# Summing the modulation columns by one pass per column, with two reorderings, in an eight-core hybrid encoder block

## The chip, the cores and the metric

The kernel runs on the 8 cores of one Trainium2 chip. Every core runs the same program on data of its own: core n computes rows 128n to 128n+127 of the output. The metric is the time of the slowest core in microseconds (us). The engines are TensorE (PE; its weight loads are listed as PEld), VectorE (DVE), ScalarE (ACT), GpSimd (POOL) and SyncE (SP), which here only issues transfers.

## The reference

One layer of a streaming encoder on x (1, 1024, 1024) and one conditioning vector c (1, 1024), all float32. What bears on the change, with the rest cut:

```python
mod = (c @ ada_w[l] + ada_b[l])[:, None, :]
shift_mix, scale_mix, gate_mix, shift_mlp, scale_mlp, gate_mlp = jnp.split(mod, 6, axis=-1)
h = rms_norm(x, norm_mix_g[l]) * (1.0 + scale_mix) + shift_mix
(da_q, da_k, da_v, sw_q, sw_k, sw_v,
 ssm_z, ssm_xbc, ssm_dt, gate_logits) = _split(h @ w_in[l], IN_SPLITS)
o_a = differential_attention(da_q, da_k, da_v, lam, da_subln_g[l], lam_init)
o_b = sliding_window_attention(sw_q, sw_k, sw_v, sw_sinks[l])
o_c = mamba2_ssd(ssm_z, ssm_xbc, ssm_dt, ssm_conv_w[l], ...)
merged = g_a * (o_a @ w_a) + g_b * (o_b @ w_b) + g_c * (o_c @ w_c)
x = x + gate_mix * (merged @ w_out[l])
h = rms_norm(x, norm_mlp_g[l]) * (1.0 + scale_mlp) + shift_mlp
x = x + gate_mlp * (jnp.square(jax.nn.relu(h @ w_mlp1[l])) @ w_mlp2[l])
return rms_norm(x, final_norm_g)
```

ada_w is 1024 x 6144. Its first 2048 columns give shift_mix and scale_mix, which the first projection needs; the other 4096 columns give 32 tiles of 128 values that are needed only after the mixers.

## The kernel before, in words

**Products.** Every large product is made of three passes. A weight unit of 128 x 1024 is split into a rounded part w_hi (on ACT, line 984) and the rest w_lo (on POOL, line 413, or on DVE, line 1365); the activations are held as h_hi and h_lo. PE sums hi·hi, hi·lo and lo·hi. `columns_job` (line 432) gives 128 output columns by all 1024 tokens from one unit in 48 matmuls; `rows_job` (line 451) gives 128 tokens by 512 columns from four units in 24. `JOB_UNITS` (line 50) fixes the order of the jobs and so of the units in the weight stream. Two PSUM buffers serve the jobs in turn. There are 5 slots for split parts, and 4 for raw units in the first stage.

**Queues.** Each engine's program is written out by hand, and semaphores tie them together. SP issues nearly all loads in one order: the load of unit n waits until the low part of unit n-4 is made (line 389).

**Start.** SP loads 4 tiles of x, the parameters and an identity, 4 more tiles of x, weight unit 0, then 16 mixing pieces (512 KB each, 8 buffers) with unit 1 and small tables between them (lines 364 to 377). ACT squares the x tiles, DVE adds them, PE sums over partitions (line 523), ACT and DVE make 1/rms, and PE spreads it (line 536). Then for each of 8 channel tiles k: PE multiplies two mixing pieces with c (`mix_rows`, line 503) and turns the result into columns (`mix_turn`, line 515); DVE forms the gain (lines 1432 and 1435), scales x (line 1444), ACT adds the shift and rounds (line 1040), DVE makes the low part (`h_low`, line 1451); PE then runs tile k of conv0, and tile k-2 of conv1. Unit 0's low part, `lo(0)`, is made by DVE at line 1393, before the reciprocal; its high part by ACT at line 1030.

**Modulation columns.** The other 4096 columns of ada_w arrive as 8 sums (`ADA_SUMS`) of 4 pieces (128 x 1024, 512 KB): in a piece, partition p holds rows p and 128+p of 256 rows, 512 columns each. For each piece DVE multiplies each half with a per-partition scalar of c and adds it to the running sum (lines 1407, 1410, 1413: two instructions of 512 columns each, with a semaphore between them). After 4 pieces PE sums the 512 columns over the partitions by 4 one-column products against ones (`ada_columns`, line 488). The pieces rotate through 4 ring slots: a slot is loaded again when its piece has been read, and the last slot of a sum only when PE has made its columns (line 352). `ADA_AFTER` says after which job's DVE work how many pieces are summed (2 to 4); SP issues them among the weights (line 399).

**Convolutions.** After a conv job DVE masks the edges (line 1472), ACT applies one tap (line 1070), DVE three more (line 1476), PE transposes (`turn`, line 557), ACT applies silu, DVE weighs by the decay (`dt_x`, line 1490), and PE adds to the state (`state`, line 572). The order on PE near the end of this stage is: conv8, ada_rest(3), state(5), conv9, ada_rest(4), turn(8), swq (4 units), turn(9), swkv, state(6), q, state(7), ada_rest(5).

Of the kernel before, what the change touches and what calls it, by code (L numbers as in the profile page):

```python
# [20 lines left out]
ALU = mybir.AluOpType  # L21
# [31 lines left out]
                ("C", ["C0", "C1"]), ("conv8", ["conv8"]), ("conv9", ["conv9"]),  # L53
                ("swq", [f"swq{i}" for i in range(4)]), ("swkv", ["swkv0", "swkv1"]), ("q", [f"q{i}" for i in range(4)])]
# [47 lines left out]
ADA_SUMS = [(s, h) for s in range(2, 6) for h in range(2)]  # L102

ADA_PIECES = 4
# [62 lines left out]
def build(nc, x_in, x_own_in, mix_in, ada_in, w_in, dt_in, par_in, con_in, da_tab, sw_tab, lam_in, fin_in, out):  # L167
    with ExitStack() as ctx:
# [73 lines left out]
        mod_columns = ms[:, 2 * P:2 * P + MODS]  # L242
# [4 lines left out]
        partial_sums = [maps[:, 2], gates[:, 2]]  # L247
        w_dt = ybuf[:, HALF:HALF + 2 * KT * HEADS].rearrange("p (k h) -> p k h", k=KT)
# [5 lines left out]
        for name in """par_in id_in con_in lam_in wdt_in x_in0 x_in1 x_in2 x_in3 x_in4 x_in5 x_in6 x_in7  # L254
            mix_in0 mix_in1 mix_in2 mix_in3 mix_in4 mix_in5 mix_in6 mix_in7 raw_in0 raw_in1 raw_in2 raw_in3
            raw_in4 raw_in5 raw_in6 raw_in7 raw_in8 raw_in9
            ada_in0 ada_in1 ada_in2 ada_in3 sw_tab_in da_tab_in x_own_in fin_in out_saved
            hi_ready lo_pool lo_dve unit_done v_done turn_done acc_free0 acc_free1
            dve_own ready lam_dots lam_exps sq_ready sq_used sq_sum sq_fed root_ready root_inverted root_spread x_scaled root_loaded
            ada_step ada_sum ada_cols mix_fed mix_rows mix_cols mix_taken mix_gain h_hi_ready h_low dt_summed dt_shift_taken dt_saved  # L260
# [13 lines left out]
        ring_loads, mix_loads = len(ADA_SUMS) * ADA_PIECES // ADA_RING, MIX_PIECES // MIX_BUFFERS  # L274
# [10 lines left out]
        def bias_loaded(h):  # L285

            return (ada_s[1], 16 * (len(ADA_SUMS) * ADA_PIECES // ADA_RING + h // 2 + 1)) if h % 2 else (S["da_tab_in"], 16 * (h // 2) + 16)

# [50 lines left out]
        def _(sp):  # L339
# [6 lines left out]
            def ada_piece(p):  # L346

                slot = p % ADA_RING
                if p < ADA_RING:
                    sp.wait_ge(S["mix_fed"], MIX_PIECES - ADA_RING + p + 1)  # L350
                elif slot == ADA_PIECES - 1:
                    sp.wait_ge(S["ada_cols"], p // ADA_PIECES)
                else:
                    sp.wait_ge(S["ada_step"], p - ADA_RING + 2)
                sp.dma_start(ring[:, slot, :], ada_in[p]).then_inc(ada_s[slot], 16)
# [28 lines left out]
            for n in range(RAW, N_UNITS):  # L384

                if raw_before(n) in WHOLE:
                    sp.wait_ge(S["unit_done"], raw_before(n) + 1)
                elif raw_before(n) is not None:
                    sp.wait_ge(*lo_ready(raw_before(n)))
                else:  # L390

                    sp.wait_ge(*((S["scored"], 2), (S["scored"], 4), (S["scored"], 6), (S["ada_cols"], len(ADA_SUMS)),
                                 (S["ada_cols"], len(ADA_SUMS)), (S["pv_done"], 2), (S["da_turned"], 2), (S["da_turned"], 3),
                                 (S["merged"], 2), (S["merged"], 2))[RAW_SLOT[n] - RAW])
# [27 lines left out]
        def _(pe):  # L422
# [9 lines left out]
            def columns_job(name, where, moving_ready=None, ks=range(KT)):  # L432
# [3 lines left out]
                for i, n in enumerate(UNITS_OF[name]):  # L436
                    split_ready(n)
                    at, start, stop = where(i)
                    pieces = [(c, min(c + HALF, stop)) for c in range(start, stop, HALF)]
                    for k in ks:  # L440
# [3 lines left out]
                        for t, (wt, h) in enumerate(((w_hi, h_hi), (w_hi, h_lo), (w_lo, h_hi))):  # L444
# [37 lines left out]

            def ada_columns(n, dst):

                pe.wait_ge(S["ada_sum"], ADA_PIECES * (n + 1))
                for j in range(4):
                    at = HALF + j * P
                    mm = pe.matmul(dst[:, j:j + 1], ring[:, ADA_RING - 1, at:at + P], ones[:, 0:1], start=True, stop=True)
                mm.then_inc(S["ada_cols"], 1)

            def ada_rest(n):
                section, half = ADA_SUMS[n]
                at = section * KT + half * 4
                ada_columns(n, mod_columns[:, at:at + 4])
# [53 lines left out]
            def window_ready(k):  # L548
                pe.wait_ge(S["h_low"], 2 * k + 2)
# [51 lines left out]
            for k in range(KT):  # L601
                if k == KT - 1:
                    dt_part(0)
                columns_job("conv0", whole, window_ready, range(k, k + 1))
# [36 lines left out]
            ada_rest(0)  # L641
# [6 lines left out]
            ada_rest(1)  # L648
# [5 lines left out]
            ada_rest(2)  # L654
# [93 lines left out]
            ada_rest(6)  # L748
# [109 lines left out]
            ada_rest(7)  # L858
# [117 lines left out]
        def _(act):  # L976
# [161 lines left out]
            tap(9)  # L1138
            silu(8)
# [5 lines left out]
            take("swq", qda[:], HALF, ACT.Copy)  # L1145
            silu(9)
            hi_to("swkv")
# [207 lines left out]
        def _(dve):  # L1355
# [37 lines left out]
            lo(0)  # L1393
# [6 lines left out]
            summed = [0]  # L1400

            def ada_sum(piece, loaded, i, before, start=0):

                first, second = piece[:, 0:HALF], piece[:, HALF:T]
                dve.wait_ge(*loaded)
                if i == start:
                    ts(first, first, c_sb[:, 2 * i:2 * i + 1], None, ALU.mult).then_inc(S["ada_step"], 1)
                else:
                    dve.wait_ge(S["ada_sum"], summed[0])
                    stt(out=first, in0=first, scalar=c_sb[:, 2 * i:2 * i + 1], in1=before[:, HALF:T],  # L1410
                        op0=ALU.mult, op1=ALU.add).then_inc(S["ada_step"], 1)
                dve.wait_ge(S["ada_step"], summed[0] + 1)
                stt(out=second, in0=second, scalar=c_sb[:, 2 * i + 1:2 * i + 2], in1=first, op0=ALU.mult, op1=ALU.add  # L1413
                    ).then_inc(S["ada_sum"], 1)
                summed[0] += 1
# [257 lines left out]
            dve.wait_ge(S["ada_cols"], len(ADA_SUMS))  # L1673
            tt(mod[:, 2 * KT:MODS], mod_columns[:, 2 * KT:MODS], par[:, C_ADAB + 2 * KT:C_ADAB + MODS], ALU.add
# [346 lines left out]
```

## Time and profile before

| what | us |
|---|---|
| median of 2 runs | 542.88 (532.03 to 553.74) |
| the profiled execution's own time | 532.07 |
| its span (slowest core, core 4) | 530.2 |
| spans of all cores | 526.1 to 530.2 |
| PE busy in the span | 497.7 (94%) |
| DVE / ACT / POOL busy | 386.2 / 284.9 / 91.4 |

The span runs from the first to the last instruction of the slowest core. A busy share is an average over stages; what an engine waited for is read per stage. An idle time in brackets stands before the instruction that it delays, with what ended it.

### The profile page before, as it was taken

The page shows a single profiled execution, that of the slowest core. Times are in us where ns is not written, and L with a number is a line of the kernel's source. Part 1 is how long each engine was busy: PE and PEld are TensorE (multiplying, and loading weights), DVE is VectorE, ACT ScalarE, POOL GpSimd, SP SyncE. Part 2 cuts the span into 40 slices and gives each one's busy share as a digit, 9 for nine tenths or more (in the row PEclk, how much of TensorE's full clock was granted, in tenths as well). Part 3 has the DMA queues.
Part 4 walks back from the last instruction along what each step waited for, and adds up shares of the span by engine and source line. Part 5 has one row for each costly group of instructions (what it writes and reads, how often), then busy time and mean ns, then how long its engine had stood idle before and what let it go on. Part 6 is the DMA issues. An engine that isn't in the chain of part 4 may idle for free.

```text
span 530.2 us, 7192 instructions; the slowest of 8 cores (526.1 to 530.2 us)
## 1 busy us (share of the span) xinstructions
PE 497.7 (94%) x2782; PEld 406.4 (77%) x2782; DVE 386.2 (73%) x467; ACT 284.9 (54%) x385; POOL 91.4 (17%) x39
## 2 busy tenths in 40 slices
PE   0899999999999998999999999999999989999994
PEld 0867678888879887888888888776885768888883
DVE  2387568787987758728569534566887789999984
ACT  4453553723323216546425447456972788888773
POOL 0000523560824215301303003200000000000000
PEclk9999999999999999999999999999999999999998
DMA  8999833367553356436764503619769999999991
GB/s 235 318 335 299 265 101 120 117 192 248 189 208 121 119 196 203 159 119 200 249 235 165 184 35 125 199 40 319 266 225 310 308 338 342 308 336 342 326 306 42
DMA packets 32288, 115.85 MB, mean 219 GB/s; under 512 B 3584, under 2 KB 4224, under 8 KB 32128
## 3 DMA queue, kind: packets, MB, share of 16 engines
q1 hardware_dynamic: 31248, 112.00, 64.2%
q10 hardware_dynamic: 1008, 3.41, 1.9%
q8 instruction: 22, 0.36, 0.3%
q14 instruction: 10, 0.08, 0.1%
HBM read 114.87 MB, written 0.52 MB: 218 GB/s over the span
## 4 chain that ended last, share of the span: by engine, by line
PE 66%; DVE 15%; DMA 9%; ACT 3%; issue 3%; POOL 2%; SPq 1%; DVEq 0%; ACTq 0%
PE acc L465 22%; PE acc L446 21%; PE acc L815 8%; DVE w_lo L1365 4%; DMA ring<-ada_pieces 3%; DMA bias<-mix_pieces 3%; DMA area<-x_t 2%; POOL w_lo L413 2%; DVE ring L1413 2%; DVE ring L1410 2%; DVE area L1476 2%; PE st L798 1%; PE acc L479 1%; DVE area L1490 1%; PE st L848 1%
## 5 line engine op out<-in xcount | busy, mean ns | idle before, releaser
L413 POOL TENSOR_TENSOR w_lo<-raw,w_hi 128x1024 fp32r<-128x1024 f32 x35 | 91.2, 2619 | 243.3 <-ACT w_hi L984 243.3
L984 ACT ACTIVATE w_hi<-raw 128x1024 fp32r<-128x1024 f32 x88 | 91.4, 1058 | 43.2 <-DMA raw<-w_stream 21.4
L465 PE MATMUL acc<-w_hi,h_hi 128*128 128x512 f32 x248 | 100.5, 405 | 4.4 <-DVE w_lo L1365 2.8
L465 PE MATMUL acc<-w_hi,h_lo 128*128 128x512 f32 x248 | 96.9, 391 | 0.0
L465 PE MATMUL acc<-w_lo,h_hi 128*128 128x512 f32 x248 | 96.7, 390 | 0.0
L1365 DVE TENSOR_TENSOR w_lo<-raw,w_hi 128x1024 fp32r<-128x1024 f32 x53 | 70.4, 1346 | 23.2 <-ACT w_hi L984 22.4
L446 PE MATMUL acc<-h_hi,w_hi 128*128 128x512 f32 (+1 forms) x240 | 75.9, 392 | 0.2 <-DVE w_lo L1365 0.2
L446 PE MATMUL acc<-h_lo,w_hi 128*128 128x512 f32 (+1 forms) x240 | 73.7, 383 | 0.0
L446 PE MATMUL acc<-h_hi,w_lo 128*128 128x512 f32 (+1 forms) x240 | 73.5, 382 | 0.0
L465 PEld LDWEIGHTS acc<-w_hi,h_hi 128*128 128x128 f32 x248 | 46.6, 188 | 18.4 <-issue 8.2
L465 PEld LDWEIGHTS acc<-w_hi,h_lo 128*128 128x128 f32 x248 | 46.5, 188 | 10.1
L465 PEld LDWEIGHTS acc<-w_lo,h_hi 128*128 128x128 f32 x248 | 46.7, 188 | 9.0 <-issue 0.5
L446 PEld LDWEIGHTS acc<-h_hi,w_lo 128*128 128x128 f32 x240 | 45.1, 188 | 9.1
L446 PEld LDWEIGHTS acc<-h_lo,w_hi 128*128 128x128 f32 x240 | 45.1, 188 | 9.1
L446 PEld LDWEIGHTS acc<-h_hi,w_hi 128*128 128x128 f32 x240 | 43.3, 189 | 10.1 <-issue 1.4
L1070 ACT ACTIVATE area<-acc,par 128x1024 f32<-128x1024 f32 x10 | 12.1, 1207 | 69.4 <-DVE acc L1472 69.4
L1476 DVE SCALAR_TENSOR_TENSOR area<-acc,par,area 128x1023 f32<-128x1023 f32 (+2 forms) x30 | 38.5, 1282 | 14.2 <-ACT area L1070 13.5
L1410 DVE SCALAR_TENSOR_TENSOR ring<-ring,par 128x512 f32<-128x512 f32 x24 | 30.2, 1259 | 9.9 <-DMA ring<-ada_pieces 8.2
L1413 DVE SCALAR_TENSOR_TENSOR ring<-ring,par 128x512 f32<-128x512 f32 x32 | 36.4, 1138 | 1.1
L1365 DVE TENSOR_TENSOR w_lo<-area,w_hi 128x1024 fp32r<-128x1024 f32 x24 | 28.8, 1222 | 0.9 <-ACT w_hi L984 0.3
L998 ACT ACTIVATE area<-acc 128x1024 f32<-128x1024 f32 (+1 forms) x10 | 9.8, 980 | 35.8 <-PE acc L446 23.2
L984 ACT ACTIVATE w_hi<-area 128x1024 fp32r<-128x1024 f32 x24 | 25.0, 1055 | 2.5 <-PE acc L465 1.9
(293 smaller groups left out, 729.2 us busy)
## 6 DMA issues: line engine op xcount, KB each, us to landing
raw<-w_stream SPq DMA_DIRECT2D x92, 512.0 KB, 5.5
ring<-ada_pieces SPq DMA_DIRECT2D x32, 512.0 KB, 5.9
area<-w_stream SPq DMA_DIRECT2D x24, 512.0 KB, 10.2
ring<-w_stream SPq DMA_DIRECT2D x15, 512.0 KB, 10.9
maps<-w_stream SPq DMA_DIRECT2D x10, 512.0 KB, 12.2
area<-x_t SPq DMA_DIRECT2D x8, 512.0 KB, 9.2
ring<-mix_pieces SPq DMA_DIRECT2D x8, 512.0 KB, 16.3
gates<-w_stream SPq DMA_DIRECT2D x8, 512.0 KB, 14.1
```

Of the source, the lines that this page charges most:

```text
L413: pool.tensor_tensor(w_lo[:, split_slot(n)], raw_unit(n), w_hi[:, split_slot(n)].bitcast(F32), ALU.subtract).then_inc(S["lo_pool"], 1)
L446: mm = pe.matmul(result(name)[:, at + a - start:at + z - start], wt[:, split_slot(n), w], h[:, k, a:z], start=k == 0 and t == 0, stop=k == ...
L465: mm = pe.matmul(result(name)[:, 0:HALF], tile_of(x, k), wt[:, split_slot(n), w], start=i == 0 and kk == 0 and t == 0, stop=n == units[-1] ...
L479: mm = pe.matmul(result(name)[:, 0:HALF], tiles[:, k * P:(k + 1) * P], raw_unit(n)[:, kk * HALF:(kk + 1) * HALF], start=k == 0, stop=n == ...
L815: mm = pe.matmul(result(name)[:, c * HALF:(c + 1) * HALF], x[:, k, blk], wt[:, split_slot(n), w], start=k == 0 and t == 0, stop=k == KT - ...
L984: act.activation(w_hi[:, split_slot(n)], raw_unit(n), ACT.Copy).then_inc(S["hi_ready"], 1)
L998: act.activation(dst, result(name)[:, 0:width], func).then_inc(freed(name)[0], 1)
L1070: act.activation(area[:, i % 2, :], result(name)[:], ACT.Identity, bias=conv_par(i, 4), scale=conv_par(i, 3)).then_inc(S["tap_done"], 1)
L1365: tt(w_lo[:, split_slot(n)], raw_unit(n), w_hi[:, split_slot(n)].bitcast(F32), ALU.subtract).then_inc(S["lo_dve"], 1)
L1410: stt(out=first, in0=first, scalar=c_sb[:, 2 * i:2 * i + 1], in1=before[:, HALF:T], op0=ALU.mult, op1=ALU.add).then_inc(S["ada_step"], 1)
L1413: stt(out=second, in0=second, scalar=c_sb[:, 2 * i + 1:2 * i + 2], in1=first, op0=ALU.mult, op1=ALU.add).then_inc(S["ada_sum"], 1)
L1476: step = stt(out=dst[:, s:T], in0=psum[:, 0:T - s], scalar=conv_par(i, TAPS - 1 - s), in1=dst[:, s:T], op0=ALU.mult, op1=ALU.add)
```

## The change

Five edits go together.

1. The 4096 columns are laid out along rows: piece p is the transposed 128 columns p, one per partition, with all 1024 rows along the free axis. One `tensor_tensor_reduce` on DVE multiplies a piece with c (loaded once as a 128 x 1024 tile of equal rows, a new 512 KB transfer) and sums it into one value per partition, which is the column tile itself. The 32 pieces stay 512 KB each. The 8 `ada_rest` steps on PE go, and a ring slot is free as soon as its piece is summed.
2. swq runs ahead of conv9, on every engine: the units in the stream, PE's jobs (turn(8) follows swq, turn(9) follows state(6)), ACT's order and DVE's. The two pieces of `ada_after("conv9")` come after `dt_x(7)`.
3. SP issues all 8 x tiles first, then parameters and identity, then mixing pieces 0 and 1, then unit 0.
4. ACT makes unit 0's high part after `mix_taken(0)`, DVE its low part after the first `x_scaled`. For tile 0 of conv0 PE waits for each operand only ahead of the pass that needs it.
5. In `columns_job` the pass with w_lo comes second and the one with h_lo third.

```diff
-ADA_SUMS = [(s, h) for s in range(2, 6) for h in range(2)]
-ADA_PIECES = 4
+ADA_PIECES = 4 * KT
...
+        c_row = gates[:, 2]
...
-                elif slot == ADA_PIECES - 1:
-                    sp.wait_ge(S["ada_cols"], p // ADA_PIECES)
                 else:
-                    sp.wait_ge(S["ada_step"], p - ADA_RING + 2)
+                    sp.wait_ge(S["ada_sum"], p - ADA_RING + 1)
...
-            x_tiles(range(0, 4))
+            x_tiles(range(0, KT))
             sp.dma_start(par[:], par_in).then_inc(S["par_in"], 16)
             sp.dma_start(con[:, K_ID:K_ID + P], con_in[:, K_ID:K_ID + P]).then_inc(S["id_in"], 16)
-            x_tiles(range(4, KT))
-            weights(0)
             for q in range(MIX_PIECES):
                 mix_piece(q)
+                if q == 1:
+                    weights(0)
...
             sp.dma_start(ybuf[:, 0:4 * HD], lam_in).then_inc(S["lam_in"], 16)
+            sp.wait_ge(S["sq_fed"], 2)
+            sp.dma_start(c_row, c_in).then_inc(S["c_row_in"], 16)
...
-                        for t, (wt, h) in enumerate(((w_hi, h_hi), (w_hi, h_lo), (w_lo, h_hi))):
+                        for t, (wt, h) in enumerate(((w_hi, h_hi), (w_lo, h_hi), (w_hi, h_lo))):
+                            if parts_late is not None:
+                                parts_late(n, k, t)
...
+            def first_tile_part(n, k, t):
+                if t == 0:
+                    pe.wait_ge(S["hi_ready"], SPLIT_COUNT[n])
+                    pe.wait_ge(S["h_hi_ready"], 2)
+                elif t == 1:
+                    pe.wait_ge(*lo_ready(n))
+                else:
+                    pe.wait_ge(S["h_low"], 2)
...
             columns_job("conv8", whole)
-            ada_rest(3)
             state(5)
+            rows_job("swq", own_tokens)
+            turn(8)
             columns_job("conv9", whole)
-            ada_rest(4)
-            turn(8)
-            rows_job("swq", own_tokens)
-            turn(9)
...
             state(6)
+            turn(9)
             rows_job("q", own_tokens)
             state(7)
-            ada_rest(5)
...
-            next_hi()
             act.wait_ge(S["sq_fed"], 3)
             root(rms[:, 1, :], square_sums[:, :, 0], D, S["root_ready"])
             mix_taken(0)
+            next_hi()
...
             tap(8)
-            tap(9)
-            silu(8)
+            hi_to("swq", 1)
...
             take("swq", qda[:], HALF, ACT.Copy)
+            silu(8)
+            tap(9)
+            hi_to("swkv")
             silu(9)
-            hi_to("swkv")
...
-            lo(0)
             dve.wait_ge(S["root_ready"], 1)
...
             def ada_piece(p):
                 slot = p % ADA_RING
-                ada_sum(ring[:, slot], (ada_s[slot], 16 * (p // ADA_RING) + 16), p % ADA_PIECES, ring[:, (p - 1) % ADA_RING])
+                dve.wait_ge(ada_s[slot], 16 * (p // ADA_RING) + 16)
+                if p == 0:
+                    dve.wait_ge(S["c_row_in"], 16)
+                dve.tensor_tensor_reduce(ring[:, slot], ring[:, slot], c_row, 1.0, 0.0, ALU.mult, ALU.add,
+                                         mod[:, 2 * KT + p:2 * KT + p + 1]).then_inc(S["ada_sum"], 1)
...
                 x_scaled(k)
+                if k == 0:
+                    lo(0)
                 h_low(k)
...
             conv(8)
             ada_after("conv8")
+            dt_x(6)
+            lo_to("conv9")
             conv(9)
-            lo_to("swq", 2)
-            dt_x(6)
-            lo_to("swq")
-            ada_after("conv9")
             lo_to("swkv")
             dt_x(7)
+            ada_after("conv9")
```

## Rows read from the trace of the kernel before

**Rows 1.** Windows: PE, PEld, DVE, ACT, POOL busy us (count); PEclk, DMA share, GB/s.
```profile
0.00:23.40 23.40, 8.29 (x52) 7.71 (x52) 7.50 (x9) 11.00 (x11) 0.20 (x4) 1.00 0.91 272
23.40:40.00 16.60, 15.28 (x214) 11.04 (x213) 12.91 (x27) 8.06 (x14) 0.00 (x0) 1.00 1.01 332
...
84.00:226.00 142.00, 137.66 (x789) 119.43 (x788) 113.65 (x102) 54.97 (x70) 58.33 (x22) 1.00 0.52 172
226.00:300.00 74.00, 73.78 (x365) 61.31 (x364) 45.46 (x49) 33.51 (x50) 12.92 (x6) 1.00 0.58 199
...
340.00:350.00 10.00, 10.00 (x44) 7.16 (x43) 3.61 (x7) 2.15 (x3) 0.00 (x0) 1.00 0.04 15
```
**Rows 2.** Chain that ended last, the start: start us, us, what.
```profile
24.52 14.85 DMA bias<-mix_pieces
```
**Rows 3.** Waits of PE, 84 to 300 us: us in total, times, longest.
```profile
PE acc L465 <- DVE w_lo L1365: 1.3, 1, 1.3
PE st L572 <- DVE area L1490: 1.2, 1, 1.2
PE tr L557 <- DVE area L1476: 1.0, 1, 1.0
PE acc L675 <- DVE w_lo L1365: 0.9, 1, 0.9
```
**Rows 4.** Timeline of PE: start us, us; one ada_rest step and the transpose behind it.
```profile
196.28 0.95 PE L488 MATMUL st<-ones,ring 128*128 128x1 f32 x8
197.09 1.07 PE L557 MATMUL tr<-con,area 128*128 128x128 f32 x8
```
**Rows 5.** A DVE group by line: count, busy us, mean ns, idle before, releaser.
```profile
L1410 DVE SCALAR_TENSOR_TENSOR ring<-ring,par 128x512 f32<-128x512 f32 x24 | 30.2, 1259 | 9.9 <-DMA ring<-ada_pieces 8.2
```
**Rows 6.** Windows of tile ring, DVE alone: the same instructions from 84 to 226 us.
```profile
84.00:226.00 142.00, 59.50 (x48) 1.00 0.52 172
```
**Rows 7.** Lines 1500 and 1705, the reducing pass: ns min/median/max, first and last start.
```profile
L1500 DVE CUSTOM_DVE_ANT_0 ybuf<-ybuf x2: 218/220/221, 72.3 to 72.5; 128x64 f32<-128x64 f32 x2
...
L1705 DVE CUSTOM_DVE_ANT_0 xtok<-tr,bias x2: 1215/1216/1216, 335.3 to 361.8; 128x1024 f32<-128x1024 f32 x2
```
**Rows 8.** Timelines of POOL and DVE, 131 to 149 us: pieces beside low parts.
```profile
131.27 10.93 POOL L413 TENSOR_TENSOR w_lo<-raw,w_hi 128x1024 fp32r<-128x1024 f32 x4 [12.55 <-ACT w_hi L984]
...
134.57 2.57 DVE L1407 TENSOR_SCALAR ring<-ring,par 128x512 f32<-128x512 f32 x1
137.17 2.77 DVE L1413 SCALAR_TENSOR_TENSOR ring<-ring,par 128x512 f32<-128x512 f32 x1
...
142.79 0.75 DVE L1413 SCALAR_TENSOR_TENSOR ring<-ring,par 128x512 f32<-128x512 f32 x1
...
148.76 1.08 DVE L1490 TENSOR_TENSOR area<-area,maps 128x896 f32<-128x896 f32 x1
```
**Rows 9.** Waits of SP's queue, 84 to 300 us.
```profile
SPq L355 <- PE st L488: 30.4, 5, 9.5
```
**Rows 10.** Timelines of DVE and PE: a conv's passes, a state; chain's row: a rows_job.
```profile
192.53 3.92 DVE L1476 SCALAR_TENSOR_TENSOR area<-acc,par,area 128x1023 f32<-128x1023 f32 x3 [1.27 <-ACT area L1070]
...
212.44 1.73 PE L572 MATMUL st<-area 128*128 128x128 f32 x14
...
326.40 5.54 PE acc L465 x24
```
**Rows 11.** Timeline of the start, DVE and PE.
```profile
21.86 1.22 DVE L1365 TENSOR_TENSOR w_lo<-raw,w_hi 128x1024 fp32r<-128x1024 f32 x1
23.79 0.20 DVE L1395 RECIPROCAL rms<-rms 128x8 f32<-128x8 f32 x1 [0.71 <-ACT rms L1001]
31.38 1.41 DVE L1451 SCALAR_TENSOR_TENSOR h_lo<-area,mod,h_hi 128x512 fp32r<-128x512 f32 x2
33.09 0.71 PE L446 MATMUL acc<-h_hi,w_hi 128*128 128x512 f32 x2
39.41 0.64 PE L503 MATMUL st<-bias,par 128*32 128x128 f32 x16 [0.31 <-DMA bias<-mix_pieces]
```

More of the change, by code:

```diff
@@ L52 @@
                 ("z1", [f"z1{i}" for i in range(4)]), ("conv6", ["conv6"]), ("conv7", ["conv7"]),
-                ("C", ["C0", "C1"]), ("conv8", ["conv8"]), ("conv9", ["conv9"]),
-                ("swq", [f"swq{i}" for i in range(4)]), ("swkv", ["swkv0", "swkv1"]), ("q", [f"q{i}" for i in range(4)])]
+                ("C", ["C0", "C1"]), ("conv8", ["conv8"]),
+                ("swq", [f"swq{i}" for i in range(4)]), ("conv9", ["conv9"]), ("swkv", ["swkv0", "swkv1"]), ("q", [f"q{i}" for i in range(4)])]
              + [("turn_swqk", []), ("k0", ["k0"]), ("turn_q", [])]
@@ L164, in settle, with build @@
         self.eng.wait_ge(self.sem, self.k)
-def build(nc, x_in, x_own_in, mix_in, ada_in, w_in, dt_in, par_in, con_in, da_tab, sw_tab, lam_in, fin_in, out):
+def build(nc, x_in, x_own_in, mix_in, ada_in, w_in, dt_in, par_in, con_in, da_tab, sw_tab, lam_in, fin_in, c_in, out):
     with ExitStack() as ctx:
@@ L241, in build @@
         mix_columns = ms[:, 3 * P:3 * P + 2 * KT]
-        mod_columns = ms[:, 2 * P:2 * P + MODS]
         rstd = tr[:]
@@ L259, in build @@
             dve_own ready lam_dots lam_exps sq_ready sq_used sq_sum sq_fed root_ready root_inverted root_spread x_scaled root_loaded
-            ada_step ada_sum ada_cols mix_fed mix_rows mix_cols mix_taken mix_gain h_hi_ready h_low dt_summed dt_shift_taken dt_saved
+            ada_sum c_row_in mix_fed mix_rows mix_cols mix_taken mix_gain h_hi_ready h_low dt_summed dt_shift_taken dt_saved
             edge_done tap_done b_own_ready turned tok_ready xd_ready state_done state_saved
@@ L273, in build @@
         raw_s = [S[f"raw_in{n}"] for n in range(RAW + MORE_RAW)]
-        ring_loads, mix_loads = len(ADA_SUMS) * ADA_PIECES // ADA_RING, MIX_PIECES // MIX_BUFFERS
+        ring_loads, mix_loads = ADA_PIECES // ADA_RING, MIX_PIECES // MIX_BUFFERS
         ada_s = [S[f"ada_in{n}"] for n in range(ADA_RING)]
@@ L285, in bias_loaded @@
         def bias_loaded(h):
-            return (ada_s[1], 16 * (len(ADA_SUMS) * ADA_PIECES // ADA_RING + h // 2 + 1)) if h % 2 else (S["da_tab_in"], 16 * (h // 2) + 16)
+            return (ada_s[1], 16 * (ADA_PIECES // ADA_RING + h // 2 + 1)) if h % 2 else (S["da_tab_in"], 16 * (h // 2) + 16)
         def split_slot(n):
@@ L390, in _ @@
                 else:
-                    sp.wait_ge(*((S["scored"], 2), (S["scored"], 4), (S["scored"], 6), (S["ada_cols"], len(ADA_SUMS)),
-                                 (S["ada_cols"], len(ADA_SUMS)), (S["pv_done"], 2), (S["da_turned"], 2), (S["da_turned"], 3),
+                    sp.wait_ge(*((S["scored"], 2), (S["scored"], 4), (S["scored"], 6), (S["ada_sum"], ADA_PIECES),
+                                 (S["ada_sum"], ADA_PIECES), (S["pv_done"], 2), (S["da_turned"], 2), (S["da_turned"], 3),
                                  (S["merged"], 2), (S["merged"], 2))[RAW_SLOT[n] - RAW])
@@ L430, in buffer_free, with columns_job @@
                     pe.wait_ge(*freed(JOBS[JOB[name] - 2]))
-            def columns_job(name, where, moving_ready=None, ks=range(KT)):
+            def columns_job(name, where, moving_ready=None, ks=range(KT), parts_late=None):
                 if ks[0] == 0:
@@ L436, in columns_job @@
                 for i, n in enumerate(UNITS_OF[name]):
-                    split_ready(n)
+                    if parts_late is None:
+                        split_ready(n)
                     at, start, stop = where(i)
@@ L481, in whole_rows_job @@
                     mm.then_inc(S["unit_done"], 1)
[L483 to L494, printed above, removed]
             def mix_rows(j):
@@ L548, in window_ready @@
             def window_ready(k):
-                pe.wait_ge(S["h_low"], 2 * k + 2)
+                if k:
+                    pe.wait_ge(S["h_low"], 2 * k + 2)
+            def first_tile_part(n, k, t):
[6 more added lines that the diff above has]
+                    pe.wait_ge(S["h_low"], 2)
             def turn(i):
@@ L603, in _ @@
                     dt_part(0)
-                columns_job("conv0", whole, window_ready, range(k, k + 1))
+                columns_job("conv0", whole, window_ready, range(k, k + 1), None if k else first_tile_part)
                 if k + LOOK < KT:
@@ L640, in _ @@
             columns_job("conv4", whole)
-            ada_rest(0)
             turn(3)
@@ L647, in _ @@
             rows_job("z1", own_tokens)
-            ada_rest(1)
             turn(5)
@@ L653, in _ @@
             columns_job("conv7", whole)
-            ada_rest(2)
             turn(6)
@@ L747, in _ @@
             pe.wait_ge(S["m_ready"], GROUPS)
-            ada_rest(6)
             y_diagonal(1)
@@ L857, in _ @@
             columns_job("k3", whole)
-            ada_rest(7)
             sw_scores(0)
@@ L1398, in _ @@
             own.mark(ts(negsink[:], par[:, C_SINK:C_SINK + SW_HEADS], -1.0, None, ALU.mult))
[L1400 to L1415, printed above, removed]
             def ada_piece(p):
                 slot = p % ADA_RING
-                ada_sum(ring[:, slot], (ada_s[slot], 16 * (p // ADA_RING) + 16), p % ADA_PIECES, ring[:, (p - 1) % ADA_RING])
+                dve.wait_ge(ada_s[slot], 16 * (p // ADA_RING) + 16)
[3 more added lines that the diff above has]
+                                         mod[:, 2 * KT + p:2 * KT + p + 1]).then_inc(S["ada_sum"], 1)
             piece = [0]
@@ L1672, in _ @@
             lo_to("k3")
-            dve.wait_ge(S["ada_cols"], len(ADA_SUMS))
-            tt(mod[:, 2 * KT:MODS], mod_columns[:, 2 * KT:MODS], par[:, C_ADAB + 2 * KT:C_ADAB + MODS], ALU.add
+            dve.wait_ge(S["ada_sum"], ADA_PIECES)
+            tt(mod[:, 2 * KT:MODS], mod[:, 2 * KT:MODS], par[:, C_ADAB + 2 * KT:C_ADAB + MODS], ALU.add
                ).then_inc(S["mod_rest"], 1)
@@ L1988 @@
     ada = a["ada_w"][0]
-    ada_rest = np.concatenate([panels(ada[:, s * D + h * HALF:s * D + (h + 1) * HALF]) for s, h in ADA_SUMS])
+    ada_rest = ada[:, 2 * D:].T.reshape(ADA_PIECES, P, D)
     by_cols = lambda s, j: ada[:, s * D + j * P:s * D + (j + 1) * P].reshape(KT, P, P).transpose(1, 0, 2).reshape(P, D)
@@ L1998 @@
         "final_g": every(a["final_norm_g"]),
+        "c_row": every(a["c"][0]),
     }
@@ L2014 @@
     names = ("x_t", "x_own", "mix_pieces", "ada_pieces", "w_stream", "w_dt", "params", "constants", "da_bias", "sw_bias",
-             "lambda_vectors", "final_g")
+             "lambda_vectors", "final_g", "c_row")
     aps = [nc.dram_tensor(n, maps[0][n].shape, F32, kind="ExternalInput").ap() for n in names]
```

## The prediction

> **What bounds the kernel now.** I read the cores first (526.1 to 530.2 us, so no core stands out), then the page's busy shares, then windows cut where the kernel's stages change, then the waits of PE. The profiled execution took 532.07 us, 1.87 more than its span of 530.2. It sits with the lower of the two timed runs (532.03) and 10.8 below their median of 542.88; I forecast for an execution like the profiled one.
>
> PE is the bound almost everywhere. From 84 to 226 us it misses only 142.00 - 137.66 = 4.34 us, from 226 to 300 only 0.22 [rows 1]. The 4.34 are four waits of 1.3, 1.2, 1.0 and 0.9 us, all on DVE [rows 3]. The granted clock is 1.00 in every stage. So a change is worth what it takes off PE's own work, plus what it takes of those waits. The start is different: the chain goes through the transfer of a mixing piece, issued at 24.52 and landed 14.85 us later at 39.4 [rows 2], while the DMA engines are full (share 1.01, 332 GB/s) [rows 1]. PE waited 0.31 us for that piece [rows 11].
>
> **The PE steps that go.** Each of the 8 `ada_rest` steps is 8 matmul instructions; from the first of them to the first of the transpose behind it are 0.81 us [rows 4]. All eight stand where PE is continuously busy. They give 8 x 0.81 = 6.48 us, if whatever PE does next is ready that much earlier.
>
> **DVE's pieces.** A piece was two instructions of 512 columns. Over 84 to 226 us, 48 instructions (24 of the 32 pieces) took 59.50 us, 2.48 us a piece [rows 6]. An undisturbed half takes 0.75 us, one beside POOL's low parts 2.57 to 2.77 us [rows 8], so a meeting costs about 2.0. On average a piece loses 2.48 - 1.50 = 0.98 us to such meetings, 0.49 an instruction.
>
> The new pass over 1024 columns with both sources in SBUF is not in the trace. The same operation took 1.216 us for 1024 columns with one source in PSUM and 0.220 us for 64 columns with both in SBUF [rows 7]. A line through the two has 0.15 us fixed and (1.216 - 0.220) / 960 = 1.04 ns a column; the old half, also with two sources in SBUF, took 0.75 for 512 columns [rows 8] where it gives 0.69. So the lower bound is 1.22 us, undisturbed. The upper one from these rows is 1.22 + 2.0 = 3.2, each pass meeting POOL. I take 1.22 + 0.49 = 1.71: one meeting per piece at the share seen now, since one instruction stands where two stood. That frees 24 x 0.77 = 18.5 us of DVE between 84 and 226 us. The rest of DVE's work there, 113.65 - 59.50 = 54.15 us, and 24 x 1.71 = 41.0 make 95 us in a stage that shrinks to some 133, so DVE has room.
>
> The Trainium skill's page "Vector Engine (DVE) Microarchitecture Reference", section "Points that are easy to get wrong", speaks against this change: an instruction of the scalar-tensor-tensor form with two SBUF sources that are not bf16 is said to run at half throughput, because both read ports are taken. The trace does not agree for the old half, an instruction of that form without a kept sum: at half rate its 512 columns would take 1.2 us, not 0.75. No row shows 1024 columns with both sources in SBUF and a sum kept, so it stays a rival below.
>
> **The transfers of the pieces.** SP stood 30.4 us behind ada_rest [rows 9], because the last slot of a sum came free only when PE had made its columns, and DVE then waited 8.2 us for two pieces [rows 5]. After the change a slot is free with its own pass. SP's later weight loads come earlier with it. The new 512 KB tile of c is issued about 38 us in, behind the mixing pieces. It takes 1.6 us at 332 GB/s [rows 1] ahead of pieces that are first read near 89 us, so it costs nothing; without that cover, 1.6. The wait that SP gets ahead of it is on the second round of square sums, met near 20 us.
>
> **The four waits.** The wait of 1.2 us is state(3), on `dt_x(3)`, which stands behind four pieces that took from 134.57 to 148.76, 14.2 us [rows 8]. Four passes take 6.8 us at my price and 12.8 at the upper bound. PE comes 2 x 0.81 us earlier and had waited 1.2, so DVE must be 2.8 earlier: at 1.71 it is 7.4 earlier, and at 3.2 only 1.4, to which the lost transfer waits are added. I take the wait as gone. The other three stand at the end of the stage: turn(9) on conv9's passes, swkv and q on low parts that stood behind them and behind pieces. DVE arrived late there, as it had waited for transfers shortly before.
>
> **swq ahead of conv9.** PE's instructions are the same. What it buys is distance. A conv's DVE chain is an edge mask of about 0.2, a tap of 1.27 and 3.92 of passes, 5.4 us [rows 10]. Before turn(8), PE now has state(5) and swq, 1.7 + 5.5 us [rows 10]; before turn(9) it has swkv and state(6), of about the same length. That is over 1.5 us to spare at either, and the low parts of swkv stand ahead of conv(9) on DVE rather than behind it. On ACT tap(9) and what is queued behind it (the last two high parts of q, silu(9)) waits for conv9; PE has swkv, state(6) and turn(9) before it needs any of that. I count all four waits as gone: 4.34 us. If none goes, the term is 0; new waits would make it negative, which is a rival.
>
> **The start.** With all x tiles first, the last of them is ahead of 103 + 64 KB, 0.6 us at 272 GB/s [rows 1]. Taking `lo(0)` from before the reciprocal gains nothing, as DVE idled 0.71 us there anyway; put behind the first scaling, its 1.22 us [rows 11] delays the DVE chain of tiles 0 and 1. PE took tile 1 of conv0 at 33.09, when DVE had ended at 32.79, and has 0.31 us more at the piece that landed at 39.4 [rows 11]. The bytes ahead of that piece are the same in either order, so it lands at about the same time and the start cannot gain more than a few tenths. It can lose up to 1.22 - 0.3 - 0.3 = 0.6, against which the 0.6 of the x tiles stands. I take 0, with -0.2 to +0.6 as bounds.
>
> **What follows and the sum.** The order of the three passes in `columns_job` changes no count; 0. From 300 us on the kernel is unchanged, and its loads are paced by freed slots (DMA share 0.04 from 340 to 350 us [rows 1]), so what was won arrives at the end as it is. 532.07 - 6.48 - 4.34 = 521.25, so 521.2 us. That leaves out that PE loses a little more than the shown wait when it restarts; I set this against small waits that may stay.
>
> **Rivals.** 2% of 532.07 is 10.6 us, about what a measurement of this kernel can tell from no change, so the line is at 521.4 and the forecast lies nearly on it.
>
> - The waits move instead of going: DVE or ACT is late at another place of the new order, as turn(8) with its small reserve. For it: four steps of that region were already late. Against it: 18 us of DVE freed. Only ada_rest is won: 532.07 - 6.48 = 525.6. Chance 0.15.
> - The pass runs at half rate, as both sources come from SBUF while a sum is kept: 2 x 1.04 x 1024 ns + 0.15 = 2.28 us, with meetings 2.77, dearer than the 2.48 of now. The rule of the Trainium skill quoted above would make it so. DVE then gains only the transfer waits; half of the four waits stay, some 523.5 to 525.5, I say 525. Against it: 64 columns with both sources in SBUF would then take 0.29 us, not 0.220. Chance 0.09.
> - The start loses its bound of 0.6 and a second step in the tile loop comes late as well: 522.0. Chance 0.12.
> - Slower: the pass is so dear that DVE becomes the bound from 84 to 226 us. This decides at (142 + 1.6 - 54.15) / 24 = 3.73 us a piece. Half rate and a meeting of 2.0 with POOL at every pass make 4.3: DVE then needs 54.15 + 103 = 157 us, 15 more than now, less the 1.6 of the last two ada_rest: 545. For it: meetings are seen. Against it: POOL is busy 58.33 of 142 us [rows 1], so not every pass can meet it. Chance 0.03.
> - More than forecast: the restarts count and the start gains its tenths, 519.5. Chance 0.08.
>
> **Chances and range.** The forecast keeps 0.53, its own range 520.3 to 522.3. The range over the cases is 518.3 to 526.0, which leaves out the slower rival and the edges of the others, under 0.2. Faster by over 2% means below 521.4: a bit over three quarters of the forecast's cases and the better one, 0.41 + 0.08 and little else: 0.50. Within 2%: 0.47. Slower by over 2%: 0.03.
>
> **What would show it.** Right: no matmul of the ada_rest kind; PE busy near 491 us; no PE wait above 0.3 between 84 and the end of q; the pass at 1.2 to 1.3 us alone and near 3 beside POOL, no DVE wait for pieces; the mixing piece of line 503 still landing near 39.4. Wrong: a pass of 2.2 or more when POOL is idle, PE waits of over 2 us in total between conv4 and q, or PE's first column job later than now after 39.4.

## The result and the profile after

The changed kernel takes 522.86 us (median of 9 runs, 522.36 to 525.34), the kernel before 531.88 beside it: ratio 0.984, 95% interval 0.9823 to 0.9858. That is 1.6% faster, less than the 2% set as the line. 521.2 was forecast, with a range of 518.3 to 526.0. In some executions the cores of one die run at a lower mean clock and take longer (up to 598.95 us for the kernel before): the times of the experiments are medians of the other executions, and rows are read on a die that was not slowed. The profiled execution took 522.13 us, with spans of 517.2 to 520.0 on the eight cores; core 5 was the slowest, where core 4 was before.

The page's busy times, then windows (PE, PEld, DVE, ACT, POOL busy us and count; PEclk, DMA share, GB/s), against [rows 1]:

```profile
PE 489.6 (94%) x2718; PEld 399.4 (77%) x2718; DVE 378.4 (73%) x467; ACT 285.4 (55%) x385; POOL 96.8 (19%) x39
```
```profile
23.09:41.29 18.20, 15.28 (x214) 11.14 (x213) 14.92 (x29) 9.31 (x15) 0.00 (x0) 1.00 1.00 328
84.00:216.00 132.00, 131.51 (x733) 113.79 (x731) 104.97 (x105) 54.53 (x70) 61.62 (x22) 1.00 0.56 186
216.00:290.00 74.00, 73.78 (x364) 61.01 (x363) 47.66 (x53) 34.64 (x50) 15.05 (x6) 1.00 0.61 202
```

From 84 to 216 us PE misses 0.49 us on this core, where it missed 4.34 on the slowest core in the same stage before (84 to 226). DVE is still busy for 105 us of this stage. The waits of PE (us in total, times, longest) say what is left, against [rows 3]:

```profile
PE st L491 <- DMA bias<-mix_pieces: 1.0, 1, 1.0
...
PE st L491 <- DMA gates<-mix_pieces: 0.6, 1, 0.6
PE st L571 <- DVE area L1471: 0.5, 1, 0.5
```

Of the four waits only state(3), line 571 on `dt_x(3)`, is left, with 0.5; on cores 1 and 2 it is 1.4 and 1.3. On core 5, the largest single wait between the root and 300 us is now the start's, on mixing piece 9. The pass and POOL beside it, first by form (ns min/median/max), then grouped by line from 84 to 216 us, then in order of time:

```profile
L1397 DVE CUSTOM_DVE_ANT_0 ring<-ring,gates x32: 1212/1226/3426, 90.2 to 273.9; 128x1024 f32<-128x1024 f32 x32
```
```profile
L1397 DVE CUSTOM_DVE_ANT_0 ring<-ring,gates 128x1024 f32<-128x1024 f32 x24 | 52.2, 2209 | 2.7 <-DMA ring<-ada_pieces 2.6
```
```profile
131.00 15.62 POOL L411 TENSOR_TENSOR w_lo<-raw,w_hi 128x1024 fp32r<-128x1024 f32 x5 [11.50 <-ACT w_hi L975]
...
134.30 3.39 DVE L1397 CUSTOM_DVE_ANT_0 ring<-ring,gates 128x1024 f32<-128x1024 f32 x1
...
144.30 3.40 DVE L1397 CUSTOM_DVE_ANT_0 ring<-ring,gates 128x1024 f32<-128x1024 f32 x1
...
147.63 1.08 DVE L1471 TENSOR_TENSOR area<-area,maps 128x896 f32<-128x896 f32 x1
```

Alone a pass takes 1.21 to 1.23 us, beside POOL mostly 3.4. Between 84 and 216 us 24 of them take 52.2 us; the old pieces took 59.50 [rows 6]. All four behind conv5 met POOL, so `dt_x(3)` starts at 147.63, only 1.1 us before its old time [rows 8]. SP's wait on ada_rest, 30.4 us [rows 9], is gone, and it now waits for the passes themselves:

```profile
SPq L351 <- DVE mod L1397: 9.3, 10, 3.1
```

The chain that ended last goes through the same transfer as in [rows 2] and along PE to 95 us. From there it leaves PE: through ACT, POOL's low parts, the transfer of a piece and DVE's passes it comes back at state(3), at 148.76. Behind that it stays on PE; two of its rows are the jobs that were swapped, swq and conv9:

```profile
24.23 16.38 DMA bias<-mix_pieces
...
116.08 10.32 DMA ring<-ada_pieces
126.42 1.23 DVE ring L1397
...
148.76 1.83 PE st L571 x14
...
182.66 5.50 PE acc L466 x24
...
189.04 10.89 PE acc L447 x48
```

The chain of before left PE a second time, at an `ada_rest` step, and came back only at q: through the piece whose slot that step freed, and DVE's work from there to q's low part:

```profile
183.05 0.80 PE st L488 x8
183.87 5.72 DMA ring<-ada_pieces
189.61 0.77 DVE ring L1410
...
218.19 1.22 DVE w_lo L1365
219.55 1.63 PE acc L465 x6
```

The start, in PE's timelines of core 4, then core 5 (start us, us), against the last of [rows 11]:

```profile
38.39 0.64 PE L491 MATMUL st<-bias,par 128*32 128x128 f32 x16 [0.37 <-DMA bias<-mix_pieces]
```
```profile
39.04 0.64 PE L491 MATMUL st<-swb,par 128*32 128x128 f32 x16
40.65 0.64 PE L491 MATMUL st<-bias,par 128*32 128x128 f32 x16 [0.97 <-DMA bias<-mix_pieces]
```

Mixing piece 9, the one in tile `bias`, is used at 38.39 us on one core and at 40.65 on the slowest. Most of that difference is there when the transfer is issued: on core 5 at 24.23, as the chain above shows, taking 16.38, and on core 4 at 22.34, taking 16.01 (its chain):

```profile
22.34 16.01 DMA bias<-mix_pieces
```

From the use of piece 9 to the first product of `spread_sums(0)`, which stands behind state(7) on PE, I call the stage; the rest runs to the end of the span. On the slowest cores of the two profiles (core 4 before, core 5 after) piece 9 comes at 39.41 and 40.65 (+1.24), the stage takes 183.98 and 174.34 (-9.64), the rest 306.81 and 305.01 (-1.80): -10.20 in the span, -9.94 in the execution.

### The profile page after: what moved, and what is told of

Its sections match the earlier page's. It is cut to its first block, busy times and chain, and to the rows that moved or that the text cites. A ratio compares the mean times of both kernels' runs of the same rounds, so it can differ in the third digit from the quotient of the medians.

```text
span 520.0 us, 7042 instructions; the slowest of 8 cores (517.2 to 520.0 us)
## 1 busy us (share of the span) xinstructions
PE 489.6 (94%) x2718; PEld 399.4 (77%) x2718; DVE 378.4 (73%) x467; ACT 285.4 (55%) x385; POOL 96.8 (19%) x39
## 4 chain that ended last, share of the span: by engine, by line
PE 74%; DVE 10%; DMA 7%; ACT 3%; issue 3%; POOL 2%; SPq 1%; DVEq 0%; ACTq 0%
PE acc L466 25%; PE acc L447 24%; PE acc L807 8%; DVE w_lo L1357 3%; DMA bias<-mix_pieces 3%; POOL w_lo L411 2%; DVE ring L1397 2%; DMA ring<-ada_pieces 2%; DMA area<-x_t 2%; PE st L571 2%; PE acc L511 2%; PE st L790 1%; PE acc L480 1%; PE acc L668 1%; PE st L840 1%
## 5 line engine op out<-in xcount | busy, mean ns | idle before, releaser
L411 POOL TENSOR_TENSOR w_lo<-raw,w_hi 128x1024 fp32r<-128x1024 f32 x35 | 96.6, 2777 | 227.7 <-ACT w_hi L975 227.7
L466 PE MATMUL acc<-w_hi,h_hi 128*128 128x512 f32 x248 | 100.4, 405 | 3.1 <-DVE w_lo L1357 1.6
L1397 DVE CUSTOM_DVE_ANT_0 ring<-ring,gates 128x1024 f32<-128x1024 f32 x32 | 63.8, 2030 | 2.7 <-DMA ring<-ada_pieces 2.6
L807 PE MATMUL acc<-w_hi,h_hi 128*128 128x512 f32 x64 | 25.3, 396 | 0.0
```

The source lines that it names most:

```text
L411: pool.tensor_tensor(w_lo[:, split_slot(n)], raw_unit(n), w_hi[:, split_slot(n)].bitcast(F32), ALU.subtract).then_inc(S["lo_pool"], 1)
L466: mm = pe.matmul(result(name)[:, 0:HALF], tile_of(x, k), wt[:, split_slot(n), w], start=i == 0 and kk == 0 and t == 0, stop=n == units[-1] ...
L807: mm = pe.matmul(result(name)[:, c * HALF:(c + 1) * HALF], x[:, k, blk], wt[:, split_slot(n), w], start=k == 0 and t == 0, stop=k == KT - ...
L1397: dve.tensor_tensor_reduce(ring[:, slot], ring[:, slot], c_row, 1.0, 0.0, ALU.mult, ALU.add, mod[:, 2 * KT + p:2 * KT + p + 1]).then_inc(S ...
```

## The experiments

Each kernel was timed beside the kernel before. Both columns on the right are read from PE's timelines of all eight cores. No kernel undoes edit 5 (the order of the three products) beside the passes, so its share is not measured by itself.

| kernel | time, us | ratio (95%) | piece 9 used, us | stage, us (mean) |
|---|---|---|---|---|
| before | 531.9 | 1 | 38.9 to 40.1 | 180.4 to 184.0 (181.8) |
| changed | 522.9 | 0.984 (0.982 to 0.986) | 38.4 to 40.7 | 173.8 to 175.3 (174.3) |
| passes alone | 523.2 | 0.984 (0.983 to 0.986) | 38.6 to 41.4 | 174.6 to 176.3 (175.3) |
| swap undone | 523.0 | 0.985 (0.982 to 0.987) | 38.2 to 40.5 | 174.7 to 176.1 (175.0) |
| start undone | 522.5 | 0.983 (0.982 to 0.985) | 38.1 to 40.2 | 173.8 to 174.8 (174.2) |
| PE steps back | 528.4 | 0.995 (0.993 to 0.997) | 38.2 to 40.6 | 178.66 to 178.70 (178.68) |
| half passes | 522.8 | 0.983 (0.981 to 0.986) | 38.2 to 41.0 | 174.2 to 175.5 (174.7) |
| passes in the old chain | 528.8 | 0.995 (0.993 to 0.997) | 38.0 to 40.4 | 179.0 to 180.3 (179.4) |
| swap alone (two executions) | 540.8 | 1.016 (1.014 to 1.019) | | |
| two, then dt_x | 522.0 | 0.982 (0.979 to 0.984) | 38.6 to 40.9 | 173.6 to 174.8 (174.1) |
| tables later | 521.4 | 0.980 (0.978 to 0.983) | 37.5 to 39.7 | 173.8 to 174.9 (174.1) |
| both of these | 521.9 | 0.982 (0.980 to 0.983) | 38.0 to 40.1 | 173.6 to 175.1 (173.9) |
| changed, again | 522.5 | 0.982 (0.980 to 0.984) | 38.2 to 40.6 | 173.8 to 175.1 (174.3) |

**The passes alone.** The swap and the start are undone together (the two diffs below); the order of the products and the transfer of c stay.

> The kernel before with the DVE passes alone: no ada_rest on PE, one pass a piece, the old order of swq and the old start. Theory (PE's steps are 6.5 us, the passes take most of the waits too): 523 to 525, so at least three quarters of the whole gain of 9.0. Rival (the swap and the start carry a good part): 526 or more, with the three late PE waits still there at 3 us or more.

523.2 us: the theory holds. This kernel has nearly the whole gain of 9.0 us. Waits of PE, 84 to 300 us, slowest core:

```profile
PE st L570 <- DVE area L1468: 0.8, 1, 0.8
PE acc L668 <- DVE w_lo L1355: 0.3, 1, 0.3
PE acc L447 <- DVE w_lo L1355: 0.2, 1, 0.2
```

Of the late waits, 3.2 us in [rows 3], 0.3 at swkv is left, with swq still behind conv9.

**The swap undone.**

```diff
             state(5)
+            columns_job("conv9", whole)
+            turn(8)
             rows_job("swq", own_tokens)
-            turn(8)
-            columns_job("conv9", whole)
+            turn(9)
...
             state(6)
-            turn(9)
```
(The units in the stream and ACT's and DVE's lists go back in the same way.)

> The changed kernel with swq put back behind conv9 on PE, ACT and DVE; everything else stays. Theory (the cheaper passes alone make DVE punctual, the swap adds only a reserve): at most 1 us slower than the changed kernel, 522.9 to 523.9, and the PE waits on DVE between conv8 and the end of q stay below 1 us in sum. Rival (the swap is what took the three late waits away): turn(9), swkv and q wait again, 2 to 3 us in sum, 525 to 526.

523.0 us, and one late wait, 0.3 at swkv on every core: the theory holds. The stage is 0.65 us longer on the mean, which run times don't show.

**The start undone.**

```diff
-            x_tiles(range(0, KT))
+            x_tiles(range(0, 4))
...
+            x_tiles(range(4, KT))
+            weights(0)
...
+            lo(0)
             dve.wait_ge(S["root_ready"], 1)
```

> The changed kernel with the old start: the old order of SP's loads, unit 0 split ahead of the root and the reciprocal, its low part awaited before the first tile. Theory (the start is neutral; when mixing piece 9 is used differs from core to core by more than the change moves it): 522.4 to 523.4, and piece 9 is used at 39.2 to 39.7 us on the mean of the eight cores, where both kernels so far have 39.2 to 39.5. Rival (the new start costs the 1.2 us by which the slowest core was late): 521.7 or less.

522.5 us, piece 9 used at 39.23 on the mean (39.22 in the changed kernel): the start is neutral.

**The PE steps back.**

```diff
+                for j in range(4):
+                    pe.matmul(ms[:, at + j:at + j + 1], id_, ones[:, 0:1], start=True, stop=True)
```
(called at the eight old places)

> The changed kernel with the eight PE steps put back at their old places as idle products of the same shape (four products of a 128x128 tile with a column of ones into unused columns, nobody waits for them and they wait for nobody); the output is the same. Theory (each takes 0.81 us of PE where PE is continuously busy): 6.5 us slower, 529.0 to 529.8. Rival (the old steps cost mostly through the chain that DVE, SP and the slots had on them, and PE has slack for bare products): at most 4 us slower, 527 or less.

528.4 us, 5.5 more than the changed kernel, so between the two by time. The stage settles it. It takes 178.68 us on every core, and in the changed kernel 173.79 on a core that has no wait over 0.2: 4.89 us for six steps, 0.81 each. The rest grows by 1.80 on the mean, for two. One reason why only 5.5 arrive is that the steps hide a wait: state(3) no longer waits on any core. The stage of before holds the same work of PE, so it would take about 178.68 without waits, and its waits cost 1.7 to 5.3 us by core.

**Half passes.** Is it DVE's cheaper piece that made DVE punctual, or the slot that no longer waits for PE?

```diff
-                dve.tensor_tensor_reduce(ring[:, slot], ring[:, slot], c_row, ...
+                for cols, sums_of in ((slice(0, HALF), mod[:, ...]), (slice(HALF, T), mod_late[:, p:p + 1])):
+                    step = dve.tensor_tensor_reduce(ring[:, slot, cols], ring[:, slot, cols], c_row[:, cols], ...
```

> The changed kernel with each pass over 1024 columns split into two over 512 (two kept sums, added at the end), so that DVE has about the time of before again (some 2.5 us a piece), while PE has no ada_rest and a slot is still free with its own pass. Theory (what made DVE punctual is that its pieces are cheaper): PE waits on DVE come back, 2 to 3 us in sum between 84 and 300 us, and the time is 1.5 to 3 us above the changed kernel, 524.4 to 525.9. Rival (DVE was late because pieces waited for slots that PE's ada_rest freed, and its own time has room): at most 0.6 us above it, 523.5 or less, with the PE waits below 1 us.

The theory falls. By line, 84 to 226 us, then the waits of PE from 84 us, both on the slowest core:

```profile
L1399 DVE CUSTOM_DVE_ANT_0 ring<-ring,gates 128x512 f32<-128x512 f32 x48 | 60.6, 1318 | 2.5 <-DMA ring<-ada_pieces 2.5
```
```profile
PE st L572 <- DVE area L1474: 1.3, 1, 1.3
PE acc L448 <- DVE w_lo L1358: 0.2, 1, 0.2
```

DVE works 60.6 us on 24 pieces, more than before (59.50), and the time is that of the changed kernel. The 1.3 us are state(3), up to 1.6 on another core; of late waits there is one, 0.7 at turn(8) on core 1.

**Passes in the old chain.** The other way round: the kernel with the passes alone, and ada_rest on PE with its chain; its products of the last slot are not used.

```diff
+                elif slot == ADA_RING - 1:
+                    sp.wait_ge(S["ada_cols"], p // ADA_RING)
...
+                pe.wait_ge(S["ada_sum"], 4 * (n + 1))
...
+                mm.then_inc(S["ada_cols"], 1)
```

> The kernel with the passes alone, and ada_rest put back on PE with its whole chain: PE waits for the four passes of a sum, makes four products of the last slot (their result is not used), and SP may load that slot again only after them, as before. Order of swq and start as before. So DVE has the cheap passes, but the slots are bound to PE again. Theory (DVE was late because the pieces waited for slots that PE freed; cheap passes alone do not help): the late PE waits return, 2.5 us or more in sum, 531 to 532.5, about the time of before. Rival (cheap passes are enough, the chain through PE only costs its products): 523.2 plus 5.5 to 6.5, 528.7 to 529.7, with PE waits as in the kernel with the passes alone.

The rival holds: 528.8 us, which is the passes alone plus 5.6. By line on the slowest core, then its waits:

```profile
L1416 DVE CUSTOM_DVE_ANT_0 ring<-ring,gates 128x1024 f32<-128x1024 f32 x24 | 47.9, 2027 | 9.5 <-DMA ring<-ada_pieces 9.5
```
```profile
PE acc L685 <- DVE w_lo L1375: 0.9, 1, 0.9
PE acc L450 <- DVE w_lo L1375: 0.2, 1, 0.2
```

DVE waits 9.5 us for pieces, as before (8.2 [rows 5]), and is still nearly in time: the 0.9 is swkv, and the waits at q and turn(9) are gone. So a cheaper piece is enough by itself, and so is a slot that is free with its own pass, the latter shown only with the swap in place, which the half passes keep. As far as these two show it, the late waits of before needed both a dear piece and a late slot.

**The swap alone**, on the kernel before.

> The kernel before with the swap alone: swq ahead of conv9, with ada_rest, the old pieces and the old start. Theory (the swap only gives a reserve, which the old pieces use up in part): the waits at turn(9), swkv and q shrink by 1 to 2 us, 530 to 531.2. Rival a (it does nothing at all): 531.7 to 532.4, the three waits at 3 us as before. Rival b (it is enough by itself): 529 or less, no late PE wait.

None of the three: 540.8 us, 1.6% slower than before. Core 5, where the kernel before lost 1.5 us to waits: its waits of PE, timeline of DVE from 180 to 192 us, and windows:

```profile
PE tr L557 <- DVE area L1477: 3.2, 1, 3.2
PE st L488 <- DVE ring L1414: 2.3, 1, 2.3
```
```profile
180.73 0.75 DVE L1414 SCALAR_TENSOR_TENSOR ring<-ring,par 128x512 f32<-128x512 f32 x1
185.14 0.75 DVE L1411 SCALAR_TENSOR_TENSOR ring<-ring,par 128x512 f32<-128x512 f32 x1 [3.66 <-DMA ring<-ada_pieces]
...
188.06 3.91 DVE L1477 SCALAR_TENSOR_TENSOR area<-acc,par,area 128x1023 f32<-128x1023 f32 x3 [1.28 <-ACT area L1070]
```
```profile
176.00:186.00 10.00, 10.00 (x57) 8.66 (x56) 5.85 (x7) 0.00 (x0) 2.50 (x1) 1.00 0.35 129
186.00:196.00 10.00, 6.78 (x29) 5.28 (x28) 8.62 (x7) 8.01 (x11) 6.95 (x3) 0.87 0.51 183
...
216.00:226.00 10.00, 7.71 (x42) 6.81 (x41) 9.83 (x7) 6.68 (x9) 4.89 (x2) 0.90 0.31 102
226.00:236.00 10.00, 10.00 (x45) 9.09 (x46) 3.79 (x4) 4.10 (x10) 0.00 (x0) 0.76 0.24 77
```

Between conv8 and turn(8) PE had conv9 (10.9 us) beside state(5); with the swap it has swq (5.5). DVE stood 3.66 us for a piece in the last slot, which waits for ada_rest, conv8's passes ended at 191.97, and turn(8) waited 3.2 us.

**Two, then dt_x.**

```diff
-            ada_after("conv5")
+            ada_piece(piece[0])
+            ada_piece(piece[0] + 1)
             dt_x(3)
+            ada_piece(piece[0] + 2)
+            ada_piece(piece[0] + 3)
+            piece[0] += 4
```

> The changed kernel with dt_x(3) behind two of conv5's four pieces on DVE instead of four. Theory: the PE wait at state(3), 0.5 on the slowest core of the changed kernel and up to 1.5 on cores 1 and 2, is gone on all cores, and the stage from mixing piece 9 to the first spread of sums takes 173.8 us on all eight, where it took 173.8 to 175.3; the time is 522.2 to 522.8. Rival (the two pieces that now stand ahead of conv(6) make that late): a wait at turn(6) or C, 522.9 or more.

Half right: state(3) waits 0.3 at most where it waited up to 1.4, but core 2 waits 0.6 at turn(8). The time, 522.0 us, does not differ from the changed kernel's clear of noise.

**Tables later.**

```diff
-                if q == 7:
+                if q == 13:
                     sp.dma_start(con[:, P:K_ALL], ...
```

> The changed kernel with the 136 KB of constants and the 128 KB of the dt weights loaded behind mixing piece 13 instead of piece 7. 264 KB are 0.8 us at 332 GB/s. Theory (on the slowest cores the start waits for the bytes ahead of mixing pieces 8 and 9): the latest use of piece 9 among the cores falls from 40.65 to about 40.0, the time to 522.0 to 522.5. Rival (the latest core is set by something else, the chain through ACT and DVE or the x tiles): no change, 522.9, piece 9 used at up to 40.5 on some core again.

The direction is the theory's: the latest core uses piece 9 at 39.73, earlier than in any kernel with the tables in their old place (40.05 to 41.38), and the mean over the cores is 38.7, where those have 39.1 to 39.5. The time is 521.4 us, below the theory's range, but its interval overlaps that of the changed kernel, so a gain in time is not shown. On the slowest core, PE's timeline shows no wait for it:

```profile
39.02 0.64 PE L491 MATMUL st<-swb,par 128*32 128x128 f32 x16
39.48 0.62 PE L491 MATMUL st<-bias,par 128*32 128x128 f32 x16
```

**Both of these**, with the changed kernel again on the same chip.

> The changed kernel with both edits tried alone before: dt_x(3) behind two of conv5's four pieces, and the constants and dt weights behind mixing piece 13. Theory (each takes another of the two things that are left on the slowest core, the start and the wait at state(3)): 521.0 to 521.7, 1 to 1.8 us under the changed kernel, no core uses piece 9 after 40.0 and no PE wait at state(3) is over 0.3. Rival (they do not add, as the latest core is rarely the one with the wait): 521.7 to 522.3.

> The changed kernel itself, on the same chip and beside the same runs of the kernel before as the two others of this call: 522.5 to 523.2. Over its eight cores the latest use of mixing piece 9 lies between 40.0 and 40.8 again, but not on the same core as in its first profile; if core 5 is the late one again, the lateness belongs to that core.

521.9 and 522.5 us, with intervals that overlap: the rival of the first holds. Core 0 uses piece 9 at 40.13 there, so the tables' new place does not keep the latest core early; the mean, 39.0, is early again. Its slowest core waits 1.2 us at turn(8). That is not the work of the two edits alone: the changed kernel's second profile has 1.0 there, on core 2, and its first has none. In that second profile core 1 is the late one (40.58), and core 5 uses piece 9 at 39.58, so the lateness does not belong to a core.

## Why the prediction came out as it did

- **PE's steps, -6.48:** right. 4.89 in the stage and 1.80 behind it make 6.7.
- **A pass at 1.71 us, 18.5 us of DVE freed:** mis-sized. The 1.22 alone is as bounded and a meeting costs 2.2, but the mean is 2.21, and 59.50 - 52.2 = 7.3 us came free. The failing step is "one meeting per piece at the share seen now": I carried over the share per instruction. That makes 6 meetings for 24 passes. The number of meetings carries over better: 12 of the 48 old halves met POOL (48 x 0.75 + 12 x 2.0 = 60), and 11 of the 24 passes took over 2 us; 24 x 1.22 + 11 x 2.2 = 53.5, and 52.2 were measured. It is no constant: on the slowest cores it is 14 of 48 for the half passes, and 9 of 24 for the passes alone and for those in the old chain. All four pieces behind conv5 passed even the upper bound of 3.2, with 3.4 each, and 0.5 us stayed at state(3). That the time came out all the same is luck in this step: the half passes, with no time of DVE freed, take as long.
- **The half-rate rival:** refuted: 1.22 us for 1024 columns, two SBUF sources that are not bf16 and a kept sum, where it had 2.28. The trace does not agree, for this instruction, with the rule that the prediction takes from the Trainium skill's page "Vector Engine (DVE) Microarchitecture Reference", section "Points that are easy to get wrong".
- **No wait of DVE for pieces:** missed, 2.6 us are left of 8.2. 0.97 of them, at 126.42, are on the chain that ended last, ahead of state(3).
- **The four waits, -4.34:** the sum was right, part of the reason was not. The stage says 183.98 - 178.68 = 5.30 before and 174.34 - 173.79 = 0.55 after, so 4.75. The two things set against each other are both there: PE lost more than the shown waits, and a small wait stayed, 0.5 here and up to 1.4 on other cores. The passes take the three late waits down to 0.3; the swap, credited with "distance", saves a further 0.65 us of the stage on the mean beside them, and costs 8.9 without them. My rival named turn(8) as the weak place, and it is: with the swap beside the passes, single cores wait up to 1.2 us there, and with the swap undone none does.
- **The start, 0:** right for the change, wrong for the slowest core, which started 1.24 us later than the one I read. This is what separates 521.2 from 522.1: 532.07 - 6.69 - 4.75 + 1.24 = 521.9, and 0.26 outside the span. So the two main terms gave 0.6 more than forecast, and the start took twice that back; the sum is closer than its parts. With either start, and the tables in their old place, the mean is 39.1 to 39.5 and the latest core at 40 to 41.4. Before, waits made the slowest core; four cores had 2.9 to 4.6 us of them, four 1.4 to 1.5. With these gone, the core whose piece 9 lands last sets the time in both profiles of the changed kernel, and its lateness, hidden before, comes off the gain. In other kernels of the table (swap undone, tables later, both of these) the slowest core is another one, which waits at state(3) or turn(8); the two add up. Which core is late changes from run to run; why is open. In the first profile most of it was there at the issue of piece 9, in the second most was the transfer (issued at 23.53 on core 1 and 23.02 on core 4, taking 17.00 and 15.09).

## What to carry to other kernels

When the cores differ, read the waits on every core: part of what a change takes from the slowest one is given back to the next reason for being last. When an instruction is made longer and there are fewer of them, the number of its collisions with another engine is a better guess than the share: here 12 became 9 to 11, where the share said 6. A reorder is to be priced by the reserve left at each wait it moves, and tried without its companions: here it is worth nothing that run times show beside the passes and is a loss alone.

## What the runs showed of the hardware

- In this case the granted clock fell after the larger waits. With the swap alone, PE on core 5 waits 3.2 us ahead of 192.0 and later 2.3, ahead of 224.1, and the windows above show 0.87, 0.90 and 0.76, though PE is busy throughout the last one; 1.00 is the level of 2.4 GHz, the other is 1.2, and a window's figure is a mean of the two. In the kernel before, with a wait of 1.3 us on that core, they stay at 1.00. The two executions behind the 540.8 show it too: a mean clock of 0.984 to 0.993 by core, beside 0.993 to 0.999 of the kernel before. With the swap alone the stage of core 5 is 6.9 us longer (187.3 against 180.4) where the waits grew by 4.2 (from 1.5 to 5.7).
- A DVE pass that meets a low part on POOL takes 3.40 us in place of 1.22, and a half 2.9 in place of 0.68: the addition, 2.2, is the same for both lengths. The Trainium skill's page "SBUF — State Buffer", section "Who interferes with whom", says that a DVE instruction with two SBUF inputs contends with a GpSimd instruction that reads SBUF, and calls the port pair they share an exclusive lock. An addition that does not grow with the pass agrees with that, if the pass waits out POOL's instruction and then runs at full rate; that reading is an inference, the rows show only the lengths.
